# RWKV scan: level products across row halves in four quadrants, other PSUM halves for tokens and the k-r product, decays used later

### What is the reference?

```python
def _rwkv_step(S, inp):
    r, w, kk, a, k, v = inp
    sk = jnp.einsum('bdhvk,bdhk->bdhv', S, kk)
    S = S * w[..., None, :] - sk[..., :, None] * (kk * a)[..., None, :] + v[..., :, None] * k[..., None, :]
    return S, jnp.einsum('bdhvk,bdhk->bdhv', S, r)
...
    s_final, y = lax.scan(_rwkv_step, s0.astype(jnp.float32), xs)
```

### Which lines change?

The products of a level go, for heads 4 to 7, from one row half to the other at each level, so that the 64 by 64 products of a level use all four quadrants of the array. q and qt stand in one half of two banks each, where each took one whole bank; the k-r product and the transposed tokens stand in the other halves. The copies of tokens are cut in two. The k-r product moves behind level 0. The decays of the next tile are issued one level earlier on ScalarE; VectorE's `ab`, which uses them, moves behind the last masking of the levels.

```diff
             def tokens(st, i, n, dst, sign):
                 act.wait_ge(st.e["tr_done"], 3 * i + n)
-                nc.scalar.activation(pairs(dst), st.ps[:, 3, :].rearrange("p (b h k) -> p h b k", h=2, k=CHUNK), ACT.Copy,
-                                     scale=sign).then_inc(st.e["tr_taken"], 1)
+                for q in range(2):
+                    nc.scalar.activation(pairs(dst)[:, :, 2 * q:2 * q + 2, :],
+                                         st.ps[:, 2 + q, 256:512].rearrange("p (b h k) -> p h b k", h=2, k=CHUNK), ACT.Copy,
+                                         scale=sign).then_inc(st.e["tr_taken"], 1)
...
-                nc.scalar.activation(st.UT, st.ps[:, 1, :].rearrange("p (j t) -> p j t", t=CHUNK),
-                                     ACT.Copy).then_inc(st.e["ut_ready"], 1)
+                nc.scalar.activation(pairs(st.UT), by_head(st, 2, 0), ACT.Copy).then_inc(st.e["ut_ready"], 1)
...
-                    elif i + 1 < TILES:
-                        decays(streams[lv - 4], i + 1)
+                    if lv in (3, 4) and i + 1 < TILES:
+                        decays(streams[lv - 3], i + 1)
...
-                cut(st.X[lv % 2], one_bank(st, 0), st.mask4(5 + lv), st.e["x_ready"])
+                cut(st.X[lv % 2], by_head(st, 0, 0), st.mask4(5 + lv), st.e["x_ready"])
...
-                for st in streams:
-                    cut(st.PT, by_head(st, 0, 1), st.mask4(3), st.e["p_taken"])
-                    cut(st.nf[:, :, 1, :], by_head(st, 2, 1), st.mask4(1), st.e["f_taken"])
-                for st in streams:
-                    dve.wait_ge(st.e["kr_done"], i + 1)
-                    cut(st.kg[:, :, 1, :], by_head(st, 2, 0), st.mask4(2), st.e["kr_taken"])
+                    cut(st.PT, by_head(st, 0, 1), st.mask4(3), e["p_taken"])
+                    cut(st.nf[:, :, 1, :], by_head(st, 2, 1), st.mask4(1), e["f_taken"])
                 for lv in range(1, LEVELS):
                     for st in streams:
                         corner(st, i, lv)
-                    if lv in (3, 4) and i + 1 < TILES:
-                        ab(streams[lv - 3], i + 1)
+                    if lv == 1:
+                        for st in streams:
+                            dve.wait_ge(st.e["kr_done"], i + 1)
+                            cut(st.kg[:, :, 1, :], by_head(st, 0, 1), st.mask4(2), st.e["kr_taken"])
+                if i + 1 < TILES:
+                    ab(streams[0], i + 1)
                 for st in streams:
                     dve.wait_ge(st.e["q_done"], LEVELS * i + LEVELS)
-                    cut(st.M, one_bank(st, 0), st.mask4(4), st.e["m_ready"])
+                    cut(st.M, by_head(st, 0, 0), st.mask4(4), st.e["m_ready"])
+                if i + 1 < TILES:
+                    ab(streams[1], i + 1)
...
-            def chunk_product(st, bank, left, right):
-
-                for j, c in chunks():
-                    last = mm(st.ps[rows(c), bank, rows(j)], left[rows(c), j, :], right[rows(c), j, :], start=True, stop=True)
+            def level_product(st, bank, lv, left, right):
+
+                for b in range(RB):
+                    for h, c in quads:
+                        j, at, to = h * RB + b, (c + h * lv) % 2, (c + h * (lv + 1)) % 2
+                        last = mm(by_head(st, bank, 0)[rows(to), h, b, :], left[rows(at), j, :], right[rows(at), j, :],
+                                  start=True, stop=True)
                 return last
...
-                    last = tr(st.ps[:, 3, b * P:(b + 1) * P], src[:, b, :], s.ident[:])
+                    last = tr(st.ps[:, 2 + b // 2, 256 + b % 2 * P:256 + b % 2 * P + P], src[:, b, :], s.ident[:])
...
-                for st in streams:
-                    pe.wait_ge(st.e["f_taken"], i + 1)
-                    pe.wait_ge(st.e["ut_cut"], i + 1)
-                    pair_product(st, 2, st.kT, st.rT).then_inc(st.e["kr_done"], 1)
...
-                        chunk_product(st, 0, st.UT, st.X[lv % 2]).then_inc(e["q_done"], 1)
+                        if lv == 1:
+                            pe.wait_ge(e["kr_taken"], i + 1)
+                        level_product(st, 0, lv, st.UT, st.X[lv % 2]).then_inc(e["q_done"], 1)
                         if lv < LEVELS - 1:
-                            chunk_product(st, 1, st.X[lv % 2], st.UT).then_inc(e["qt_done"], 1)
-                    for st in streams:
-                        if lv == 0:
-                            pe.wait_ge(st.e["kr_taken"], i + 1)
-                        if 1 <= lv <= 2:
-                            pe.wait_ge(st.e["tr_taken"], 3 * i + lv)
-                        if lv <= 2:
+                            if lv == 0:
+                                pe.wait_ge(e["f_taken"], i + 1)
+                            elif lv <= 3:
+                                pe.wait_ge(e["tr_taken"], 6 * i + 2 * lv)
+                            level_product(st, 2, lv, st.X[lv % 2], st.UT).then_inc(e["qt_done"], 1)
+                    if lv < 3:
+                        for st in streams:
+                            e = st.e
+                            if lv == 0:
+                                pe.wait_ge(e["x_ready"], LEVELS * i + 2)
+                                pair_product(st, 0, 1, st.kT, st.rT).then_inc(e["kr_done"], 1)
+                            pe.wait_ge(e["ut_ready"], LEVELS * i + lv + 2)
                             to_tokens(st, (st.aT, st.bT, st.kT)[lv])
```

More of the change, by code:

```diff
@@ L1066, in corner @@
                 dve.wait_ge(st.e["q_done"], LEVELS * i + lv)
-                cut(st.X[lv % 2], one_bank(st, 0), st.mask4(5 + lv), st.e["x_ready"])
-            def one_bank(st, bank):
-                return st.ps[:, bank, :].rearrange("p (h b t) -> p h b t", h=2, t=CHUNK)
+                cut(st.X[lv % 2], by_head(st, 0, 0), st.mask4(5 + lv), st.e["x_ready"])
             def whole(st):
@@ L1163, in rows, with pair_product @@
                 return slice(CHUNK * n, CHUNK * n + CHUNK)
-            def pair_product(st, bank, left, right):
+            def pair_product(st, bank, half, left, right):
                 for b in range(RB):
                     for h, c in quads:
-                        last = mm(by_head(st, bank, 0)[rows(c), h, b, :], left[rows(h), b, rows(c)],
+                        last = mm(by_head(st, bank, half)[rows(c), h, b, :], left[rows(h), b, rows(c)],
                                   right[rows(h), b, rows(c)], start=(b == 0), stop=(b == RB - 1))
@@ L1243, in _ @@
                     pe.wait_ge(st.e["f_taken"], i + 1)
-                    pe.wait_ge(st.e["tr_taken"], 3 * i + 3)
+                    pe.wait_ge(st.e["tr_taken"], 6 * i + 6)
                     twin_product(st, st.M, st.nf).then_inc(st.e["wf_done"], 1)
```

### Where does the old version spend its time?

How to read it: one execution, slowest core, us unless ns; L and a number is a source line. 1 busy time by engine, 2 the same in 40 slices (tenths; PEclk the granted TensorE clock), 3 DMA queues, 4 the chain that set the end, 5 groups by cost and what they waited for, 6 DMA issues and landing times. The chain is left out here.

```text
span 6082.5 us, 118166 instructions
## 1 busy us (share of the span) xinstructions
PE 5516.9 (91%) x47684; PEld 5328.2 (88%) x47684; DVE 3273.7 (54%) x6040; ACT 2191.9 (36%) x2677; POOL 2127.9 (35%) x968
## 2 busy tenths in 40 slices
PE   5877787899999999999979678798999999999999
PEld 2756787899999999999968477698999999999999
DVE  4544446756565136566645444485656541666655
ACT  4433222255555622222223322224555554222221
POOL 0001122355566543343300011224566565333332
PEclk8988898999999999999989789899999999999999
DMA  5200011245555464545411000223555556554443
GB/s 199 83 31 13 3 58 67 98 159 176 180 178 180 157 231 165 174 162 173 144 70 51 19 5 3 79 84 117 175 179 177 178 169 221 170 177 162 168 167 111
DMA packets 303981, 777.46 MB, mean 128 GB/s; under 512 B 23724, under 2 KB 109228, under 8 KB 299496
## 3 DMA queue, kind: packets, MB, share of 16 engines
q1 hardware_dynamic: 303592, 771.94, 37.8%
HBM read 586.52 MB, written 185.34 MB: 127 GB/s over the span
## 5 line engine op out<-in xcount | busy, mean ns | idle before, releaser
L2112 POOL TENSOR_TENSOR ex_v_lo<-ex_v_raw,ex_v_hi 128x1024 fp32r<-128x1024 f32 x256 | 691.9, 2724 | 1071.4 <-ACT ex_v_hi L2018 1071.4
L335 PE MATMUL ex_ps<-tk_h_hi,tk_u_hi 128*128 128x320 f32 x4096 | 965.1, 317 | 43.7 <-POOL tk_u_lo L2100 34.9
L2100 POOL TENSOR_TENSOR tk_u_lo<-tk_u_raw,tk_u_hi 128x1024 fp32r<-128x1024 f32 x256 | 645.0, 2520 | 878.9 <-ACT tk_u_hi L1988 862.0
L335 PE MATMUL ex_ps<-ex_wa_hi,ex_v_hi 128*128 128x320 f32 x4096 | 935.2, 310 | 18.8 <-issue 18.8
L335 PE MATMUL ex_ps<-tk_h_hi,tk_u_lo 128*128 128x320 f32 x4096 | 937.2, 310 | 0.0
L335 PE MATMUL ex_ps<-tk_h_lo,tk_u_hi 128*128 128x320 f32 x4096 | 935.9, 310 | 0.0
L335 PE MATMUL ex_ps<-ex_wa_lo,ex_v_hi 128*128 128x320 f32 x4096 | 934.8, 309 | 0.0
L335 PE MATMUL ex_ps<-ex_wa_hi,ex_v_lo 128*128 128x320 f32 x4096 | 934.4, 309 | 0.0
L2272 DVE TENSOR_TENSOR ex_y<-ex_y,ex_ps 128x640 f32<-128x640 f32 x496 | 405.5, 818 | 672.2 <-PE ex_ps L335 667.2
L335 PEld LDWEIGHTS ex_ps<-tk_h_hi,tk_u_hi 128*128 128x128 f32 x4096 | 679.1, 189 | 45.7 <-POOL tk_u_lo L2100 35.8
L335 PEld LDWEIGHTS ex_ps<-ex_wa_hi,ex_v_hi 128*128 128x128 f32 x4096 | 686.1, 188 | 19.3 <-issue 19.3
(11 more groups left out here) (321 smaller groups left out, 8014.0 us busy)
## 6 DMA issues: line engine op xcount, KB each, us to landing
tk_u_raw<-in_expert_u SPq DMA_DIRECT2D x256, 512.0 KB, 4.3
ex_v_raw<-in_expert_v SPq DMA_DIRECT2D x256, 512.0 KB, 3.4
act_spill<-tk_act_e SPq DMA_DIRECT2D x256, 320.0 KB, 2.3
grid_scratch<-tk_grid SPq DMA_DIRECT2D x160, 512.0 KB, 5.6
ex_g<-grid_scratch SPq DMA_DIRECT2D x64, 1280.0 KB, 10.3
x<-in_w_mod_rows SPq DMA_DIRECT2D x192, 256.0 KB, 4.7
ex_a<-act_spill SPq DMA_DIRECT2D x32, 1280.0 KB, 6.4
x<-act_spill SPq DMA_DIRECT2D x32, 1280.0 KB, 6.7
```

The costliest lines, as they stand in the source:

```text
L335: ins = nc.tensor.matmul(out[:, q, 0:HALF], a, b[:, q * HALF:(q + 1) * HALF], start=(first and n == 0), stop=(last and n == 2))
L2100: nc.gpsimd.tensor_tensor(u_lo[:, at % 2], u_raw[:, at % 3], u_hi[:, at % 2].bitcast(F32), ALU.subtract).then_inc(e["u_split"], 1)
L2112: nc.gpsimd.tensor_tensor(v_lo[h][:, k], v_raw[:, k], v_hi[h][:, k].bitcast(F32), ALU.subtract).then_inc(e["v_split"], 1)
```

### What were the times without the change?

| what | value |
|---|---|
| median of 3 runs | 6085.45 us |
| lowest and highest | 6083.84, 6093.95 us |
| profiled execution | 6084.29 us |
| span of its trace | 6082.5 us |
| TensorE matmul (PE) busy | 5516.9 us (91%) |
| VectorE (DVE) busy | 3273.7 us (54%) |
| ScalarE (ACT) busy | 2191.9 us (36%) |
| GpSimd (POOL) busy | 2127.9 us (35%) |
| PE busy in 525 to 820 us, most of the first layer's scan | 236.29 of 295.00 us, granted clock 0.89 |
| PE busy in 3503 to 3800 us, most of the second layer's scan | 238.52 of 297.00 us, granted clock 0.88 |

### Faster or slower?

Change in run time: -2.6%.

The changed kernel takes 5931.34 us (median of 4 runs, 5927.28 to 5935.18), against 6087.59 us for the kernel before on the same chip: the ratio is 0.9742, with a 95% interval from 0.9725 to 0.9759. It is 156 us faster.

What follows compares the result with a forecast made beforehand. The scan was taken as its own stage, bounded by TensorE in early levels and by VectorE later. Terms summed to 19 us a tile; 18 for eight tiles and 10 for each last tile made 164 us: 5921 us, between 5880 and 5965.

Steps and rivals of the forecast that it cites:

- The waits for the decays: In each tile, two waits of 4.44 us ahead of levels 4 and 5 go; net 6 us, as decays and `ab` remain.
- the slow products: Products of 32 records behind those waits take 1.78 us against 1.02 us; shorter gaps win back an estimated 3 us a tile.
- The quadrants: A tile's 22 level products speed up in four quadrants: at most 10 us, net 7 us after copy, mask and transpose waits.
- Level 0 without the k-r product ahead of it: At a tile's start, level 0 no longer stands behind the k-r product and its 3.78 us wait: 3 us.
- The last tiles: Each layer's last tile, which has no decays, gains 10 us: 20 us in all.
- The eight other tiles: The eight tiles that have a following one gain 18 us each, 144 us in all.
- The way to end slower: Neighbouring products run one behind the other: 22 lose 17 us a tile, new waits 3; about 6160 us, slower 0.04.

### Why was the prediction right in its total, and where it was wrong?

The main cause of the gain is that the decays are used later. The kernel has ten tiles of 128 tokens, five in each layer; in each tile the matrices are inverted in six levels, 0 to 5. In the kernel before, VectorE stood in `ab`, waiting for ScalarE's decays, with the masking of X behind it, and TensorE waited 4.44 us ahead of level 4 and again ahead of level 5. With this part of the change alone the kernel took 5985.48 us against 6089.24 us, 104 us of the 156; put back in the changed kernel, it cost 82 us. The forecast of 5921 us, between 5880 and 5965, named this cause among four, and 5931.34 us was measured. That the total came so close is in part luck, as errors of its terms cancelled.

- **The waits for the decays: too small.** I took 6 us net for the two waits of together 8.9 us in each tile, since the decays had still to be done, and 3 us for the products behind them that ran slowly: 9 us. Measured with this part alone: 13.2 us in the tile from which the prediction was read, which was the slowest, and 12.0 in the mean of three. The decays cost nothing: TensorE was busy for 3.73 of 3.73 us in both levels with ScalarE's decays beside it. So the step that failed is the 3 us taken off for them. And the slow products gave back 4.2 us and not 3: TensorE's busy time in that tile fell from 50.55 to 46.34 us; the clock was 0.66 in level 4 and 0.87 behind it, and became 1.00.
- **The quadrants: too large.** The products of heads 4 to 7 go from one row half to the other, so that four quadrants work. I took at most 10 us from 22 products, 7 us net of the chain through copy and mask. With this crossing alone undone a middle tile took 48.50 us where the changed kernel took 44.80 in the mean, 3.7 us, and the kernel lost 32 us. The price of a product was right: levels 1 and 2 are 1.84 us shorter each, 0.46 us for a product. But levels 3 and 4 gain only 0.79 and 0.90 us, as ScalarE's decays stand ahead of the copies: with half of the products left out these levels still took 2.93 and 2.53 us, where the changed kernel takes 2.94 and, without a long gap, 2.54. From level 5 on, the tile compared is 0.8 us longer with crossing than without; TensorE waits there 0.43 and 0.86 us for VectorE, which has `ab` ahead of the last masking. And TensorE now stops for its instructions, which I had not thought of. Four such gaps, of 0.39, 1.07, 1.20 and 1.58 us, add up to 4.2 us in the last tile alone.
- **Level 0 without the k-r product ahead of it: too large here.** I took 3 us; the start of the tile fell from 15.22 to 14.08 us. TensorE now waits twice for about 1.9 us ahead of the first products of the two streams, both times for GpSimd's addition, which in the last tile ends at 718.14 and 721.14 us, with the products at 718.21 and 721.21. The second addition comes late since VectorE finishes one stream before the other. In the tile compared the clock fell to 0.76 in this stretch; in the tile before it the clock stayed at 1.00 with nearly the same waits, 1.93 and 1.69 us, and the stretch took 11.83 us. Why the clock fell in the one and not in the other stays open. The k-r move, the other PSUM halves and the order of VectorE's masking together account for 22 us: the kernel before with the decays moved took 5985.48 us, the changed kernel with its products kept in two quadrants 5963.43 us. They were not tried one by one.
- **The last tiles: too large.** A layer's last tile has no decays to move. I took 10 us for each; 3.7 us was measured in the first layer (50.72 to 47.03 us). About 2.4 us of it comes from the quadrants: without crossing this tile took 49.39 us. The gaps for instructions fall there undamped: levels 1 and 2 take 3.95 and 4.64 us, where 3.40 us was seen without a long gap.
- **The eight other tiles: right as a sum.** 18 us was taken; 18.0 us was measured in the mean of the first layer's three middle tiles: too little was taken for the decays, too much for the quadrants and for level 0.
- **The way to end slower did not come.** The fear was that neighbouring products, which now share a row or a column half, would run one behind the other. But a product of 32 records starts 0.46 us after the one ahead of it, where it was 0.93 us.

### What carries over to other kernels?

Work that must wait for another engine should not stand ahead of instructions for which a third engine waits. Issuing the decays one level earlier and using them behind the levels gave 104 us, and beside products in two quadrants the work itself vanished. When an engine's work is made denser, look for what feeds it next, here the instructions themselves: halving a product's time gave its full 0.46 us only where the next block had come and ScalarE's copies kept up. And a gain that opens idle time can lose some of it to the clock, so compare granted clocks by stretch before a product's price is multiplied by its count: the same start of a tile took 11.83 us at 1.00 and 14.08 us at 0.76.

### What did the runs show of the hardware?

TensorE can outrun its instructions. In four quadrants 32 loads and 32 products take 0.46 us, 64 instructions, and in the last tile gaps of 0.39 to 1.58 us come 127 loads apart, each ending 2.2 to 2.4 us after the start of a packet of instructions. With the products kept in two quadrants, at 0.93 us for the same, there are none in the level products. The Trainium skill, "Runtime: NRT & Kernel Launch", section "Instruction fetch mechanics", says that instructions are refilled in blocks of 16 KiB, each of 256 instructions, and that this is hidden since they are issued more slowly than they arrive. The block agrees with the 11 packets of 0.18 MB in a tile and with the 127 loads and products between gaps. That it is hidden does not hold here, and the measurement decides.

VectorE's small copy of decays (128x8, float32) took 0.81 us in the kernel before, at 686.47 us, while a multiplication of GpSimd's ran from 685.99 to 687.25 us. In the changed kernel none runs beside it, and it takes 0.17 us. The Trainium skill, "SBUF — State Buffer", section "SBUF: two separate sides", says that VectorE and GpSimd share a pair of ports, and that a VectorE instruction in a two-port mode and one of GpSimd's lock each other out of them for a whole instruction. The two ends, 687.28 and 687.25 us, agree with that; the run does not show in which mode the copy ran.
